# A conditioned two-block decoder on one core: the first norm, its modulation and the first four units of conv-in, by column slices

### What does this kernel compute?

```python
mod = silu(c) @ ada_w[i] + ada_b[i]                # c: [1, 1024], ada_w[i]: [1024, 6 * 1024]
sh1, sc1, gt1, sh2, sc2, gt2 = split(mod, 6)       # sets 0 to 5 of layer 0
h = rmsnorm(x, norm_g[i, 0]) * (1 + sc1) + sh1     # x: [256, 1024]
b_gate, c_gate, hv = split(h @ w_in, 3)            # w_in: [1024, 3072]
u = c_gate * hv
y = (b_gate * causal_conv3(u)) @ w_out
x = x + gt1 * y
h = rmsnorm(x, norm_g[i, 1]) * (1 + sc2) + sh2     # into the MLP, and x = x + gt2 * mlp(h)
```

### Which lines change?

The order of loads at the start becomes: the small vectors, the constants, `x`, and then four slices of three 1 MB loads each: 256 columns of set 0, 256 columns of set 1, and 256 rows of the first 1024 columns of the conv-in weight. For each slice TensorE multiplies the two pieces (`slice_products`), ScalarE copies the sums, TensorE turns them into columns (`slice_turn`), VectorE makes shift and gain (`add_slice`), and two tiles of `h` are scaled and split. Then the slice's 256 weight rows are split and multiplied by these two tiles (`slice_rows`), into four PSUM banks that accumulate over the four slices. So units 0 to 3 of conv-in are done by rows, units 4 to 11 by columns as before. Set 3, which was weighed on VectorE, is multiplied on TensorE (pieces 12 to 15), and the pieces of sets 2 to 5 are loaded and used at other places of conv-in and conv-out. `MORE_STEPS` shifts the counts of the semaphores of the sets.

```diff
         w_in_a, w_kv = A["w_in_a_2"][0], A["w_kv_b_2"]
-        U_CONV_IN = add_dense(A["conv_w_in"][0], 3 * D)
+        SLICES = 4
+        U_CONV_IN = len(units)
+        for k in range(SLICES):
+            sliced.add(add([(0, UC, A["conv_w_in"][0][UC * k:UC * (k + 1), 0:D].rearrange("(t p) n -> p t n", p=P))]))
+        for j in range(SLICES, 12):
+            add(cols(A["conv_w_in"][0], j * UC))
         U_CONV_OUT = add_wide(A["conv_w_out"][0])
...
-        ADA_LOADS = [ADA_PIECES * s + q for s in ADA_ORDER for q in range(ADA_PIECES)]
-
-        WEIGHED_SETS = (2, 3, 5, 7, 8, 9, 10)
+        ADA_LOADS = [ADA_PIECES * s + q for q in range(ADA_PIECES) for s in ADA_ORDER[0:2]]
+        ADA_LOADS += [ADA_PIECES * s + q for s in ADA_ORDER[2:] for q in range(ADA_PIECES)]
+        MORE_STEPS = ADA_PIECES - 2
+
+        WEIGHED_SETS = (2, 5, 7, 8, 9, 10)
...
-        PRODUCTS_AT = {10: (16, 17), 11: (18, 19), 16: (27,)}
+        PRODUCTS_AT = {9: (12,), 10: (13,), 11: (14,), 12: (15,), 13: (16,), 14: (17, 18), 15: (19,), 16: (26,), 17: (27,)}
...
+        slice_sums = acc[3]
+        slice_turns = slice_sums[:, :, :].rearrange("p i n -> p (i n)")[:, 0:4]
+        conv_banks = (un[V_CONV % 2], un[(V_CONV + 1) % 2], stat_ps, misc, acc[1], acc[2])
+
+        def conv_bank(j):
+            return conv_banks[j] if j < len(conv_banks) else un[(V_CONV + j) % 2]
...
 
-            for k in range(ADA_FIRST):
-                sp.dma_start(ada_buf[ada_slot(k)][:], ada_src(k)).then_inc(ada_first_landed[k], 16)
-                if k == 0:
-                    sp.dma_start(vec_in[:, 0:2, :], A["vec_table"][0:2 * P].rearrange("(t r) q -> r t q", r=P)).then_inc(vec_loaded, 16)
-                    sp.dma_start(vec_in[0:N_VEC - 2 * P, 2, :], A["vec_table"][2 * P:]).then_inc(vec_loaded, 16)
-                    sp.dma_start(const[0][:], A["const_table"][:, CONST_AT[0]:CONST_AT[1]]).then_inc(const_in, 16)
-                if k == 1:
-                    sp.dma_start(x[:], A["x"][0].rearrange("(a p) d -> p a d", p=P)).then_inc(x_loaded, 16)
-            for u in range(NU):
+            sp.dma_start(vec_in[:, 0:2, :], A["vec_table"][0:2 * P].rearrange("(t r) q -> r t q", r=P)).then_inc(vec_loaded, 16)
+            sp.dma_start(vec_in[0:N_VEC - 2 * P, 2, :], A["vec_table"][2 * P:]).then_inc(vec_loaded, 16)
+            sp.dma_start(const[0][:], A["const_table"][:, CONST_AT[0]:CONST_AT[1]]).then_inc(const_in, 16)
+            sp.dma_start(x[:], A["x"][0].rearrange("(a p) d -> p a d", p=P)).then_inc(x_loaded, 16)
+            for q in range(SLICES):
+                for k in ADA_LOADS[2 * q:2 * q + 2]:
+                    sp.dma_start(ada_slices(k), ada_src(k)).then_inc(ada_first_landed[k], 16)
+                load_unit(U_CONV_IN + q)
+            for u in range(SLICES, NU):
                 if u == U_MLP[0] + 8:
...
-                base = H_BASE[n]
+            def tile_high(n, t, gain_, shift):
+
+                act.wait_ge(turned, KT * TURNED.index(n) + t + 1)
+                if t % 2:
+                    link(A_(tmp[:, t, :], turned_tile(t, n), ACT.Identity, scale=gain_[:, t:t + 1], bias=shift[:, t:t + 1]))
+                else:
+                    act.wait_ge(full_made, H_BASE[n] // 2 + t // 2 + 1)
+                A_(h_hi[:, t, :], tmp[:, t, :], ACT.Copy).then_inc(h_hi_made, 1)
+
...
+            def copy_slice(q):
+
+                act.wait_ge(ada_used, 2 * q + 2)
+                if q:
+                    act.wait_ge(ada_turned, q)
+                A_(ada_both[:], slice_sums[:], ACT.Copy).then_inc(ada_copied, 1)
+
             norm_stats(N_CONV)
-            copy_set(0)
-            copy_set(1)
-            norm_split(N_CONV, gain[:, 0, :], mods[0][:, 0:8], between=0)
-            split(1)
-            for j in range(12):
+            for q in range(SLICES):
+                copy_slice(q)
+                tile_high(N_CONV, 2 * q, gain[:, 0, :], mods[0][:, 0:8])
+                tile_high(N_CONV, 2 * q + 1, gain[:, 0, :], mods[0][:, 0:8])
+                split(U_CONV_IN + q)
+            split(U_CONV_IN + SLICES)
+            split(U_CONV_IN + SLICES + 1)
+            for j in range(SLICES):
+                evac(U_CONV_IN + SLICES - 1, V_CONV + j, b_gate[:, 2 * j:2 * j + 2, :])
+            for j in range(SLICES, 12):
                 if j < 8:
-                    dst = (b_gate if j < 4 else tmp)[:, 2 * (j % 4):2 * (j % 4) + 2, :]
-                    evac(U_CONV_IN + j, V_CONV + j, dst)
+                    evac(U_CONV_IN + j, V_CONV + j, tmp[:, 2 * (j % 4):2 * (j % 4) + 2, :])
...
+            def tile_full(n, t, gain_, shift):
+
+                dve.wait_ge(turned, KT * TURNED.index(n) + t + 1)
+                V.tensor_scalar(tmp[:, t, :], turned_tile(t, n), gain_[:, t:t + 1], shift[:, t:t + 1], ALU.mult, ALU.add).then_inc(full_made, 1)
+
+            def tile_low(n, t):
+
+                dve.wait_ge(h_hi_made, H_BASE[n] + t + 1)
+                V.tensor_tensor(h_lo[:, t, :], tmp[:, t, :], h_hi[:, t, :].bitcast(F32), ALU.subtract).then_inc(h_lo_made, 1)
...
+            def add_slice(q):
+
+                at_slice = lambda m, c0: m[:, c0:c0 + 2 * KT].rearrange("p (i t) -> p i t", i=2)[:, :, 2 * q:2 * q + 2]
+                dve.wait_ge(ada_turned, q + 1)
+                V.scalar_tensor_tensor(out=at_slice(mods[0], 0), in0=slice_turns.rearrange("p (i b) -> p i b", i=2), scalar=1.0 / 32,
+                                       in1=at_slice(vecT, VEC_ADA_B), op0=ALU.mult, op1=ALU.add).then_inc(ada_added, 1)
+                dve.wait_ge(ada_added, q + 1)
+                c = slice(2 * q, 2 * q + 2)
+                link(V.scalar_tensor_tensor(out=gain[:, 0, c], in0=mods[0][:, KT + 2 * q:KT + 2 * q + 2], scalar=1.0,
+                                            in1=vecT[:, VEC_NORM_G + 2 * q:VEC_NORM_G + 2 * q + 2], op0=ALU.add, op1=ALU.mult))
+
             norm_stats(N_CONV)
-            add_set(0)
-            add_set(1)
-            mod_gain(0, 0)
-            norm_split(N_CONV, gain[:, 0, :], mods[0][:, 0:8], between=0)
-            split(1)
+            for q in range(SLICES):
+                add_slice(q)
+                tile_full(N_CONV, 2 * q, gain[:, 0, :], mods[0][:, 0:8])
+                tile_low(N_CONV, 2 * q)
+                tile_low(N_CONV, 2 * q + 1)
+                split(U_CONV_IN + q)
+            split(U_CONV_IN + SLICES)
+            split(U_CONV_IN + SLICES + 1)
...
+            def slice_products(q, i):
+
+                k = ADA_LOADS[2 * q + i]
+                pe.wait_ge(ada_first_landed[k], 16)
+                if q == 0 and i == 0:
+                    pe.wait_ge(rep_ready, 1)
+                if q and i == 0:
+                    pe.wait_ge(ada_added, q)
+                for t in range(KT):
+                    g = t % 4
+                    ins = MM(slice_sums[32 * g:32 * g + 32, i, :], c_rep[:, t, :], ada_slices(k)[:, t, :], start=(t < 4), stop=(t >= 4), skip_group_check=True)
+                ins.then_inc(ada_used, 1)
+
+            def slice_turn(q):
+
+                pe.wait_ge(ada_copied, q + 1)
+                for i in range(2):
+                    for b in range(2):
+                        ins = MM(slice_turns[:, 2 * i + b:2 * i + b + 1], ada_both[:, i, P * b:P * b + P], ones_w[:, 0:1], start=True, stop=True)
+                ins.then_inc(ada_turned, 1)
+
+            def slice_rows(q, t, j0, j1):
+
+                u, kt = U_CONV_IN + q, 2 * q + t
+                wh, wl = w_hi_slice[u % 2], w_lo_slice[u % 2]
+                pe.wait_ge(h_lo_made, kt + 1)
+                pe.wait_ge(lo_made, 2 * u + t + 1)
+                for j in range(j0, j1):
+                    for m in range(2):
+                        c = slice(UC * j + P * m, UC * j + P * m + P)
+                        ins = three(conv_bank(j)[:, m, :], wh[:, t, c], wl[:, t, c], h_hi[:, kt, :], h_lo[:, kt, :], kt == 0 and m == 0, kt == KT - 1)
+                return ins
 
...
-            for k in range(ADA_FIRST):
-                ada_products(k)
-            turn_set(0)
-            turn_set(1)
-
-            for j in range(12):
-                free_bank(V_CONV + j)
-                unit(U_CONV_IN + j, un[(V_CONV + j) % 2], (h_hi, h_lo), h_ready(N_CONV) if j == 0 else None)
+            pe.wait_ge(xs_high_made, QT)
+            for t in (4, 5):
+                for a in range(QT):
+                    turn_tile(N_CONV, t, a)
+            slice_products(0, 0)
+            slice_products(0, 1)
+            slice_turn(0)
+            for q in range(SLICES):
+                slice_rows(q, 0, 0, SLICES)
+                if q == 0:
+                    pe.wait_ge(h_lo_made, 2)
+                    for t in (6, 7):
+                        for a in range(QT):
+                            turn_tile(N_CONV, t, a)
+                if q + 1 < SLICES:
+                    slice_products(q + 1, 0)
+                slice_rows(q, 1, 0, 2)
+                if q + 1 < SLICES:
+                    slice_products(q + 1, 1)
```

(156 more changed lines are left out.)

### What does the profiler show before the change?

The page is one execution under the profiler, slowest core; times in us unless marked ns, Lnnn a source line. Parts: engine busy times, 40 slices in busy tenths (PEclk is TensorE's granted clock), DMA queues, the critical chain, the costliest instruction groups (busy, mean ns, idle before and its releaser), DMA issues.

```text
span 1394.4 us, 24888 instructions
## 1 busy us (share of the span) xinstructions
PE 1325.4 (95%) x10503; PEld 1151.9 (83%) x10503; DVE 949.6 (68%) x1423; ACT 695.6 (50%) x1185; POOL 119.9 (9%) x113
## 2 busy tenths in 40 slices
PE   3999999999999999989999997999999999999997
PEld 1998888897999888778888785788888898888886
DVE  1787798976668666575566887576557677766655
ACT  2544544444557344464445556564445566654443
POOL 0000000010100754100000031000000021000000
PEclk9999999999999999999999999999999999999999
DMA  9997799985240012246565542265565544465551
GB/s 361 375 337 243 288 361 377 343 325 164 92 150 33 3 34 89 66 161 203 183 189 165 163 151 74 91 206 187 181 201 165 160 143 151 138 203 189 181 184 58
DMA packets 177559, 256.87 MB, mean 184 GB/s; under 512 B 10472, under 2 KB 122536, under 8 KB 177448
## 3 DMA queue, kind: packets, MB, share of 16 engines
q1 hardware_dynamic: 177448, 255.28, 54.7%
HBM read 254.21 MB, written 1.05 MB: 183 GB/s over the span
## 4 chain that ended last, share of the span: by engine, by line
PE 87%; DVE 8%; ACT 3%; issue 1%; DMA 1%; SPq 0%; DVEq 0%; ACTq 0%
PE acc L2230 10%; PE acc L2232 10%; PE acc L2231 10%; PE un L2175 7%; PE un L2176 7%; PE un L2177 7%; PE side L2213 7%; PE un L2213 6%; PE acc L2557 3%; PE side L2214 3%; PE un L2214 3%; DVE w_lo L1457 2%; PE side L2557 2%; PE side L2341 1%; PE un L2557 1%
## 5 line engine op out<-in xcount | busy, mean ns | idle before, releaser
L1457 DVE TENSOR_TENSOR w_lo<-stage,w_hi 128x1024 fp32r<-128x1024 f32 (+1 forms) x374 | 448.9, 1236 | 162.2 <-ACT w_hi L868 161.1
L868 ACT ACTIVATE w_hi<-stage 128x1024 fp32r<-128x1024 f32 (+1 forms) x378 | 380.3, 1050 | 212.9 <-PE acc L2232 193.1
L2230 PE MATMUL acc<-w_hi,z_hi 128*128 128x512 f32 x640 | 253.4, 396 | 2.1 <-DVE z_lo L1903 1.2
L2232 PE MATMUL acc<-w_hi,z_lo 128*128 128x512 f32 x640 | 249.8, 390 | 0.0
L2231 PE MATMUL acc<-w_lo,z_hi 128*128 128x512 f32 x640 | 249.8, 390 | 0.0
L2175 PE MATMUL un<-h_both,w_hi 128*128 128x256 f32 x736 | 216.8, 295 | 4.4 <-DVE h_both L1515 2.8
L2176 PE MATMUL un<-h_both,w_hi 128*128 128x256 f32 x736 | 209.8, 285 | 0.0
L2177 PE MATMUL un<-h_both,w_lo 128*128 128x256 f32 x736 | 209.7, 285 | 0.0
L2175 PEld LDWEIGHTS un<-h_both,w_hi 128*128 128x128 f32 x736 | 142.8, 194 | 11.6 <-issue 6.3
L2230 PEld LDWEIGHTS acc<-w_hi,z_hi 128*128 128x128 f32 x640 | 120.5, 188 | 29.3 <-issue 3.4
L2176 PEld LDWEIGHTS un<-h_both,w_hi 128*128 128x128 f32 x736 | 143.0, 194 | 1.2 <-issue 0.7
(11 more groups left out here) (388 smaller groups left out, 1899.2 us busy)
## 6 DMA issues: line engine op xcount, KB each, us to landing
stage<-in_mlp_w SPq DMA_DIRECT2D x64, 1024.0 KB
ada_buf<-in_ada_w SPq DMA_DIRECT2D x48, 1024.0 KB, 10.7
stage<-in_w_up SPq DMA_DIRECT2D x32, 1024.0 KB
stage<-in_w_down SPq DMA_DIRECT2D x32, 1024.0 KB
stage<-in_conv_w_in SPq DMA_DIRECT2D x12, 1024.0 KB
stage<-in_rw_w_rkv SPq DMA_DIRECT2D x12, 1024.0 KB
stage<-in_w_in_a SPq DMA_DIRECT2D x8, 1024.0 KB
stage<-in_w_kv_b SPq DMA_DIRECT2D x8, 1024.0 KB
```

What stands on the lines that cost most here:

```text
L868: A_(w_hi[u % 2][:, half, 0:n], stage[u % NSTAGE][:, half, 0:n], ACT.Copy).then_inc(hi_made, 1)
L1457: V.tensor_tensor(w_lo[u % 2][:, half, 0:n], stage[u % NSTAGE][:, half, 0:n], w_hi[u % 2][:, half, 0:n].bitcast(F32), ALU.subtract).then_i ...
L2230: MM(y, z_hi[:, kt, q], wh[:, i, :], start=(first and kt == 0), stop=False, skip_group_check=True)
L2232: ins = MM(y, z_lo[:, kt, q], wh[:, i, :], start=False, stop=(last and kt == KT - 1), skip_group_check=True)
```

### How fast was the old version?

| | |
|---|---|
| median time, three runs | 1393.83 us (1393.8 to 1395.09) |
| profiled execution: its time, its span | 1396.15 us, 1394.4 us |
| busy: TensorE, its weight loads, VectorE, ScalarE | 1325.4 (95%), 1151.9, 949.6, 695.6 us |
| chain that ended last, by engine | TensorE 87%, VectorE 8%, ScalarE 3%, DMA 1% |
| mean DMA rate over the span | 184 GB/s |

### Did it help?

Change in run time: +1.7%.

The changed kernel takes 1417.62 us (median; 1416.61 to 1419.67) against 1393.82: ratio 1.0172, 95% interval 1.0158 to 1.0186, so 23.8 us slower. The traced execution took 1416.79 us, its span is 1415.0 us.

A forecast was written before the change was run, and what follows sets the result against it. TensorE was taken to bound this stage, its matmuls running without a gap from conv-in's start. Terms 15 + 6 + 5.6 + 3 - 10.7 gave 19 us slower; with a little taken off, 1410 us was predicted, range 1398 to 1420.

The forecast's parts named there:

- The earlier start: Start of conv-in: first matmul at 25.5 us, as `x` lands earlier and one slice needs two pieces; 10.7 us gained.
- Three gaps: Conv-in, between slices: the chain from turn to weight split stands open three times after the start, 3 x 5 = 15 us lost.
- The clock: Conv-in, behind the three gaps: TensorE restarts at half speed, 2 us each, 6 us lost.
- the amount taken off: Whole kernel: a little taken off the 19 us sum, as the clock need not fall every time.
- The slices' products: Conv-in: six pieces for slices 1 to 3 move behind the start, 0.93 us each, 5.6 us lost.
- Set 3 by products: TensorE, modulation set 3: four pieces added less one sum, 3 us lost.
- The other side: Conv-in: gaps mostly filled, a slice costing little beyond 48 matmuls and two products; about 1390 us, faster given 0.14.

### Why was the prediction right, and where its sizes were off?

The forecast was slower, 1410 us in a range of 1398 to 1420; the kernel took 1417.6 against 1393.8.

**The main cause.** TensorE's program puts the turn of a slice's modulation behind all the rows of the slice before, and the rows that follow need everything that this turn starts. So TensorE stands still for 4.73 us at each of the slices 1 to 3 (36.51 to 41.24 us the first time), and runs at half clock behind it. With the same matmuls and products in another order on TensorE alone, each turn and each pair of products one step earlier, so that they lie over the chain, the kernel took 1395.3 us: 22.3 of the 23.8 us came back.

**The earlier start: right.** The first conv-in matmul was forecast for 25.5 us and came at 25.61, against 36.53 before: `x` lands at 7.6 us, ahead of the modulation weights, and one slice needs two pieces of them where all eight were needed.

**Three gaps: right in kind; the turn itself was left out.** Forecast were 5 us each, counted from the end of the turn, 15 us in all. Measured: a wait of 4.73 us behind each turn, and the turn of 0.80 us ahead of it, three times, 16.6 us. The turn (four matmuls of one column each) was named in the chain, but its time stood at nothing in the sum: 2.4 us. More than half of the wait was the order of two more programs: with the weights' split put ahead of the modulation's chain on ScalarE and VectorE the wait was 2.0 us, and the kernel took 1403.8.

**The clock: the amount taken off failed.** The terms added up to 19 us, 6 of them for the stretches at half clock behind the three gaps, and some 3 us of the sum were taken off because the clock need not fall every time. It fell behind every one of these gaps: the 24 matmuls after the first two took 5.06 and 5.47 us, where 2.9 would do at full speed. With the gaps filled by idle matmuls the kernel took 1411.5 us, 6.1 us less by the medians and 5 by the ratios: the 6 us that stood in the sum. The Trainium skill, page "TensorE: Matmul & The Clock Gate", section "What's actually happening", says of this gate that "the default state is throttled, and activity releases the throttle"; the trace agrees, with a granted clock of 0.50 from 40 to 45 us, which is the lower of its two levels, 1.2 GHz.

**The slices' products: right.** Six pieces of the first two sets moved behind the start, forecast at 0.93 us each, measured at 1.00 to 1.09: 6.1 us.

**Set 3 by products: too small.** Set 3 of the modulation, which VectorE weighed before, is multiplied on TensorE now. Forecast were 3 us for these four pieces, less one sum. By the traces the way from the start of conv-out to the first MLP's norm took 4.6 us more than before (conv-out starts 17.1 us later than before, the last scaling ahead of the norm 21.7), as the products of sets 3 and 4 now stand between its units, where set 4's stood in conv-in before; the first MLP took 1.3 us more, since one piece left the wait of its norm, where it had cost nothing. In conv-in one product and one sum fell away, about 1.5 us (0.93 and 0.57). A count of the pieces missed that a piece in a wait is free and one between matmuls costs 1.00 us. With 24 of the 32 matmuls of set 3 left out, which is 1.35 us of work, the stretch up to the norm was 1.40 us shorter in the trace, so these pieces stand on the path; the kernel took 1417.2 us, the same within the scatter of its runs. The size of the whole term rests on the traces and not on a run of its own.

**The sum.** The measured terms, -10.9 (start) + 16.6 (gaps) + 6.1 (products) + 6.1 (clock) + 4.4 (other sets: 4.6 + 1.3 - 1.5), add up to 22.3 us, against 23.8 measured. Of the rest, 0.8 us is a wait of TensorE near 110 us for a set that VectorE weighs; it wasn't tested by itself, and the last 0.7 us stay open. The forecast of 1410 us was 7.6 us low: some 3 us by what was taken off, 3.4 by terms that were too small, and 1.5 by what stood in no term. These three err to the same side; against them stands only the wait of a gap, forecast at 5 us and measured at 4.73.

**The other side, about 1390 us with the gaps mostly filled: not reached.** With TensorE's program one slice ahead the gaps were all but gone and conv-out started 4 us sooner than in the kernel before, but the kernel took 1395.3 us: by the trace the first MLP's gate row came 0.9 us later than before, as the way to it now holds the products of sets 3 and 4.

### What carries over to other kernels?

Cutting a stage into slices to start sooner pays only if the in-order program of the bottleneck engine has other work to do over each slice's chain of small steps; count the chain once for each slice, unless the order lays something over it. And count what the change pushes behind the slices: here even the better order (1395.3 us) only came back to about the time of the kernel before. Put the step that starts a chain (here the turn) as early in that program as its inputs allow, and on the helper engines put first what is ready first (here the weights). Each gap on TensorE between slices cost its length and then a stretch at half clock (behind the first, 24 matmuls in 5.06 us instead of 2.9), so put a term for that behind each such gap and take nothing off without a row that shows it.

### What did the runs show of the hardware?

- TensorE's clock fell behind a wait of 2.0 us as well as behind one of 4.7. With the weights split first (waits of 2.0 us) the matmuls behind the first gap between slices went back to 0.21 us each after 0.8 us at 0.12; with TensorE's program one slice ahead they did the same behind the one wait left, of 1.8 us.
- Two runs of nearly the same program can differ by 2 to 3 us a long way behind the change. From the gate row of the first MLP to that of the second it took 293.1 us in the kernel before, 291.1 in the changed one and 290.2 with TensorE's program one slice ahead. The granted clock (third number from the end) of one stretch there, the norm of the second layer, is 0.91 in the kernel before and 1.00 in the changed one:

```profile
340.00:360.00 20.00, 18.48 (x94) 15.35 (x95) 17.72 (x43) 6.82 (x13) 7.54 (x8) 0.91 0.32 96
```

```profile
360.00:380.00 20.00, 17.94 (x137) 14.34 (x126) 16.99 (x44) 7.41 (x17) 7.54 (x8) 1.00 0.39 113
```

The idle time is alike (1.5 and 2.1 us of 20), and the clock fell in one and not in the other. The two traces stand 23.0 us apart at the gate row and 20.6 us at their ends, and 1.6 us of this change arises at the start of this stretch: the first scaling of the norm starts 23.0 us apart (341.31 and 364.26 us), and four products later the distance is 21.4 us (346.55 and 367.92), as three of the four took 0.87 to 0.96 us at half clock in the kernel before and 0.48 or 0.49 in the changed one. It is one reason why differences of a microsecond, such as that of the products left out, are not to be read from a few runs.
